# Splitting the first block of each u_b tile five row blocks ahead of use, and placing the u_a rows behind the first gate_b panel

## The diff under test

Two edits, both for the long cores only.

In `LONG_UNITS`, ("gate_b", 1, 0) moves behind the two u_a units. In the second burst the six blocks behind gate_b 0 are now u_a blocks; u_a 1 fills the third, and gate_b 1 comes in the fourth. With it the turns change places: diff 0 and diff 1 stand behind tile 3, and the turn of gate_b 1 behind tile 4.

In `ranks`, the step of (u_b, n, 0), n from 1 to 15, is overwritten: it is the fifth row block from the end of the burst that stands ahead of tile n, or the first one where the burst has fewer (the one ahead of tile 1 has four). (u_b, n, 1) stays where it is.

```diff
--- before.py
+++ after.py
@@ -73,7 +73,7 @@
 BETWEEN = [("gate_a", 0, 0), ("gate_a", 1, 0), ("mix", 0, 0), ("gate_b", 1, 0), ("mix", 1, 0), *(("m_a", p, 0) for p in range(PANELS)),
            ("gate_b", 2, 0), *(("proj_a", p, 0) for p in range(PANELS)), ("m_b", 0, 0), ("gate_b", 3, 0), *(("m_b", p, 0) for p in range(1, PANELS)),
            *(("proj_b", p, 0) for p in range(PANELS))]
-LONG_UNITS = [("gate_b", 0, 0), ("gate_b", 1, 0), ("u_a", 0, 0), ("u_a", 1, 0), ("gate_a", 0, 0), ("gate_a", 1, 0), ("mix", 0, 0), ("gate_b", 2, 0), ("mix", 1, 0),
+LONG_UNITS = [("gate_b", 0, 0), ("u_a", 0, 0), ("u_a", 1, 0), ("gate_b", 1, 0), ("gate_a", 0, 0), ("gate_a", 1, 0), ("mix", 0, 0), ("gate_b", 2, 0), ("mix", 1, 0),
               *(("m_a", p, 0) for p in range(PANELS)), ("gate_b", 3, 0), *(("proj_a", p, 0) for p in range(PANELS)), *(("m_b", p, 0) for p in range(PANELS)),
               *(("proj_b", p, 0) for p in range(PANELS))]
 LAST = [("proj_b", p, 1) for p in range(PANELS)] + [("out", p, 0) for p in range(PANELS)]
@@ -86,6 +86,7 @@
 RECUR = {"decay_parts": 1, "gated": 1, "less": 2, "root": 4, "decay": 5, "drive": 7, "scan": 7, "y_b": 8}
 OUT_EARLY = 4
 ROW_TICK = 0.06
+SPLIT_AHEAD = 5
 GATES_AT = {(1, 3): 0} | {(n + 1, 1): n for n in range(1, DT - 1)}
 WITH_N = {"small_hi": -3, "small_load": -1, "copy_ub": 0, "conv": 0.12, "conv_split": 0.36, "gate_tanh": 2, "decay_parts": 2, "gated": 2, "less": 3, "root": 3,
           "decay": 4, "drive": 4, "scan": 5, "y_b": 6}
@@ -276,6 +277,10 @@
         others = [j for j, b in enumerate(self.blocks) if b[0] != "u_b"]
         made = {j: begins[ub_blocks[k - 1]] if k else 0 for k, j in enumerate(ub_blocks) if self.is_split[j]}
         made |= {j: begins[others[k - AHEAD]] if k >= AHEAD else 0 for k, j in enumerate(others) if self.is_split[j]}
+        if self.r.halves:
+            for n in range(1, DT):
+                burst = [i for i in range(self.at["u_b", n - 1, UB_TICKS - 1], self.at["u_b", n, 0]) if self.steps[i][0] == "row"]
+                made[self.at["block", "u_b", n, 0]] = burst[max(len(burst) - SPLIT_AHEAD, 0)]
         self.splits, self.split_rank = [[] for _ in self.steps], {}
         for k, j in enumerate(sorted(made, key=lambda j: (made[j], j))):
             self.splits[made[j]].append(j)
```

## What the kernel has to compute

```python
proj = jnp.einsum('btd,de->bte', x, w_in)
u_a, gate_a, u_b, gate_b, m_a, m_b = jnp.split(proj, cuts, axis=-1)
# branch a: window means of u_a (2, 4, 8, 16 rows), minus u_a, mixed by group
y_a = mixed_a * jax.nn.silu(gate_a)
# branch b: 4-tap convolution of u_b, two block-diagonal gates, a recurrence
a = jnp.exp(log_a)
b = jnp.sqrt(-jnp.expm1(2.0 * log_a)) * (i * xc).astype(f32)
_, h = lax.associative_scan(_lin_combine, (a, b), axis=1)
y_b = h * jax.nn.silu(gate_b)
merged = (g_a * jnp.einsum('btc,cd->btd', y_a, w_proj_a)
          + g_b * jnp.einsum('btc,cd->btd', y_b, w_proj_b))
out = jnp.einsum('btd,de->bte', merged, w_out)
y = _layernorm(DEEPNORM_ALPHA * x.astype(f32) + out.astype(f32), ln_g, ln_b)
```

## The kernel as it stood

| | us |
|---|---|
| median of 3 runs | 474.91 (471.47 to 480.61) |
| the profiled execution | 474.03 |
| its slowest core's span (core 2) | 472.2 |
| PE busy | 427.4 (91%) |
| DVE busy | 249.6 (53%) |
| ACT busy | 182.7 (39%) |
| POOL busy | 35.8 (8%) |
| read from HBM | 135.96 MB, 289 GB/s over the span |

### Profiler output for the unedited kernel

One profiled execution on the slowest core, in us unless ns is written; L12 is line 12 of the kernel. 1 busy time (PEld: TensorE's weight loads), 2 busy tenths in 40 slices (PEclk: granted clock), 3 DMA queues, 4 the chain that ended last, 5 costly groups with the idle time before them and its releaser, 6 DMA issues.

```text
span 472.2 us, 5096 instructions; the slowest of 8 cores (451.1 to 472.2 us)
## 1 busy us (share of the span) xinstructions
PE 427.4 (91%) x1780; PEld 237.4 (50%) x1780; DVE 249.6 (53%) x369; ACT 182.7 (39%) x244; POOL 35.8 (8%) x68
## 2 busy tenths in 40 slices
PE   7779929999999999999999999999999998699950
PEld 3447317356384747473847465655656473123200
DVE  3626374517236455647384665647372946553424
ACT  3612434314243545353345453544536442421100
POOL 1310100000001000001011010100000000000002
PEclk9999978999999999999999999999999999979995
DMA  7999999891986989999999999999999999999922
GB/s 210 324 344 328 309 345 324 229 323 58 285 284 196 316 283 303 273 314 253 315 326 339 340 319 306 344 340 316 330 306 314 295 324 340 342 324 326 339 69 49
DMA packets 40019, 137.01 MB, mean 290 GB/s; under 512 B 4787, under 2 KB 7075, under 8 KB 39730
## 3 DMA queue, kind: packets, MB, share of 16 engines
q1 hardware_dynamic: 37106, 131.82, 86.6%
q10 hardware_dynamic: 2480, 3.11, 2.2%
q0 software_dynamic: 400, 1.67, 1.4%
HBM read 135.96 MB, written 0.62 MB: 289 GB/s over the span
## 4 chain that ended last, share of the span: by engine, by line
PE 74%; DMA 12%; DVE 6%; SPq 3%; ACT 2%; issue 2%; DVEq 0%; ACTq 0%
PE ps L648 28%; PE ps L589 12%; PE ps L590 11%; PE ps L591 11%; PE ps L643 6%; DMA sb_all_raw<-ub_w 5%; DMA sb_long_tail_raw<-row_w 4%; DMA sb_all_raw<-long_x 3%; PE ps L601 2%; PE ps L602 2%; PE ps L603 2%; SPq L542 1%; SPq L534 1%; PE ps L693 1%; DVE sb_long_conv_x L916 1%
## 5 line engine op out<-in xcount | busy, mean ns | idle before, releaser
L589 PE MATMUL ps<-sb_long_x_s,sb_long_hi 128*128 128x512 f32 x256 | 105.1, 410 | 7.8 <-DVE sb_long_x_s L867 5.0
L590 PE MATMUL ps<-sb_long_x_s,sb_long_hi 128*128 128x512 f32 x256 | 102.2, 399 | 0.0
L591 PE MATMUL ps<-sb_long_x_s,sb_long_lo 128*128 128x512 f32 x256 | 102.1, 399 | 0.0
L648 PE MATMUL ps<-sb_all_raw,sb_long_x_own 128*64 128x512 f32 x448 | 100.3, 595 | 0.0
L589 PEld LDWEIGHTS ps<-sb_long_x_s,sb_long_hi 128*128 128x128 f32 x256 | 48.8, 190 | 33.8 <-issue 10.0
L648 PEld LDWEIGHTS ps<-sb_all_raw,sb_long_x_own 128*64 128x64 f32 x448 | 32.4, 137 | 58.8 <-issue 58.4
L867 DVE TENSOR_TENSOR sb_long_lo<-sb_all_raw,sb_long_hi 128x1024 fp32r<-128x1024 f32 x32 | 39.0, 1218 | 30.9 <-ACT sb_long_hi L720 30.8
L591 PEld LDWEIGHTS ps<-sb_long_x_s,sb_long_lo 128*128 128x128 f32 x256 | 48.8, 191 | 11.8
L590 PEld LDWEIGHTS ps<-sb_long_x_s,sb_long_hi 128*128 128x128 f32 x256 | 48.8, 191 | 10.9 <-issue 0.2
L932 DVE SCALAR_TENSOR_TENSOR sb_long_gx<-sb_long_i_tanh,sb_long_conv_x 128x512 f32<-128x512 f32 x16 | 11.1, 692 | 67.9 <-ACT sb_long_i_tanh L762 67.9
L761 ACT ACTIVATE sb_long_r_tanh<-ps,sb_long_bias_ri 128x512 f32<-128x512 f32 x16 | 11.0, 689 | 84.4 <-PE ps L603 79.8
(11 more groups left out here) (106 smaller groups left out, 421.1 us busy)
## 6 DMA issues: line engine op xcount, KB each, us to landing
sb_all_raw<-row_w SPq DMA_DIRECT2D x190, 512.0 KB, 13.4
sb_all_raw<-ub_w SPq DMA_DIRECT2D x32, 512.0 KB, 12.7
sb_long_tail_raw<-row_w SPq DMA_DIRECT2D x18, 512.0 KB, 15.9
sb_all_raw<-long_x SPq DMA_DIRECT2D x8, 512.0 KB, 9.1
sb_long_small_raw<-lru_w ACTq DMA_DIRECT2D x15, 128.0 KB, 6.4
sb_long_pool_w<-pool_w ACTq DMA_DIRECT2D x1, 1024.0 KB, 12.9
sb_long_bias<-b_merge SPq DMA_DIRECT2D x8, 128.0 KB, 11.2
sb_long_tanh_a<-ln_g POOLq DMA_DIRECT2D x1, 512.0 KB, 6.5
```

Of the source, the lines that this page charges most:

```text
L589: pe.matmul(out, hi, b.x_s[:, k, 0:r.u], start=k == 0, stop=False)
L590: pe.matmul(out, hi, b.x_s[:, k, r.u:], start=False, stop=False)
L591: ins = pe.matmul(out, lo, b.x_s[:, k, 0:r.u], start=False, stop=k == DT - 1)
L648: ins = pe.matmul(out, x, w, start=begin, stop=end)
```

## On the chip

Faster: a run takes 2.7% less time than it did.

The changed kernel takes 459.86 us in the median of four executions (459.36 to 461.05), against 474.2 for the kernel before (four executions, the three of the table above among them): a ratio of 0.9729, 95% interval 0.9706 to 0.9752, so 2.7% faster. The profiled execution took 459.61 us. In two later sets, each on one chip, the ratio came out as 0.9757 (0.971 to 0.9805) and 0.973 (0.9704 to 0.9756). Some executions fall into a slower state whatever the kernel, so ratios, and the times of the experiments with eight blocks ahead and with the late pool_w load, are taken from the undisturbed ones alone, and a ratio can differ by some tenths of a per cent from the quotient of two medians.

A forecast was written before the change was run, and what follows sets the result against it. PE was taken to set the pace, with its 9.7 us gate_tok wait the target. Core 2's terms -9.66 - 2.6 - 0.6 + 0.6 = -12.3; slowest span 460 to 461 plus 1.8 gave 462 us, range 458 to 470.

The forecast's parts named there:

- case forecast: Whole kernel: the expected outcome, 462 us, in a band of 458.5 to 465, chance 0.62.
- Step 1: Split of (u_b, 2, 0) moved later: landing stays at 54.66, gate_tok ready at 59.0 us; with later transposes, -9.66 us.
- Step 2: Transposes of gate_b 0: six u_a blocks pull 5.2 us of work ahead, PE arrives about 63.4, whole stall goes, -9.66.
- Step 3: After the transposes' stall, 68.4 to 74.2 us: high clock instead of 0.51, -2.6 us.
- Step 4: Tile 0: copy_ub 0 goes ahead of the split of (u_b, 1, 0), so the gates need not wait, -0.6 us.
- Step 5: Ahead of tile 1: ACT's four loads, pool_w last, take bandwidth from (u_b, 1, 0), +0.6 us.
- Step 6: Later tiles: first split five row blocks before use, 0.7 us to spare ahead of tile 8, cost 0.
- The carry: To the kernel's end: the weight stream can make up 12 us, with 19.2 us of room against 12.3.
- The floor: Core 7, short program: gains on the long cores count until they come down to its span, 451.1 us.
- chain-late rival: Before the transposes: gate_tok still at 68.3, 4.9 us of stall and the slow clock stay, 469 us, chance 0.10.
- slower rival: Thirteen tiles: late splits put lo 1.5 us behind PE in each, 19.5 against 12.3, 481 us, chance 0.08.
- stream rival: Last stage: weight stream does not catch up; 468 us with half the gain lost, 474 with all, chance 0.13.

The follow-up runs named there:

- the first experiment: Changed kernel with the splits moved but the old burst order (gate_b 1 directly behind gate_b 0): 465.76 us, ratio 0.9762 to the kernel before.
- the last experiment: Changed kernel with (u_b, 1, 0) asked for two row blocks earlier and ACT's pool_w load issued at that block's step: 463.08 us, ratio 0.9723.

## Looking back

### Why the prediction came out as it did

The forecast was 462 us, with 461.0 for the slowest span; measured were 459.86 and 457.7. The case forecast is the one that happened, but larger than summed: on core 2 -14.5 in place of -12.3, on core 3 -14.9 in place of -11.0. As a ratio the forecast (462 of 474.91, 0.9728) meets the measured 0.9729, and that much is luck, since the sum of the terms was 2.2 and 3.9 us off on the two cores.

- Step 1, gate_tok 4.3 us behind the landing: 4.2. That the landing would not change was wrong: it came at 55.90 in place of 54.66 on core 2, and 0.8 us later in the mean over the seven cores, so gate_tok came at 60.1 and not 59.0. Why it moved stays open; the cover was large enough for it.
- Step 2, five us of u_a cover: PE came to the transposes at 62.16 (63.4 forecast), with no stall. What the cover is for I had wrong in the first experiment: I looked at the transposes alone, while tile 2's lo, one step ahead, is what PE would meet first.
- Step 3, the clock back at 68.4 to 74.2: right, 1.00 against 0.51. The sign that went with it, full clock from 36 to 390 us, was missed in two places: core 0 has 0.78 from 36 to 38, and core 2 has 0.67 from 384 to 388, while the kernel before has 1.00 on that core from 360 to 412. Steps 1 to 3 together were 12.3 us. PE was 1.64 us ahead at the start of the second burst (46.72 against 48.36) and 14.0 at 200 us, so they brought 12.4.
- Step 4, the gates' wait gone: right. Its return with the split of tile 1 at its old place shows it, though not in the time.
- Step 5, +0.6 for ACT's loads: not there. On core 2 the block did land 0.86 us later (31.48 against 30.62), but in the mean over the seven cores it landed at 30.9 in both kernels, and issuing pool_w later moved nothing either. By equal turns between the queues, as the Trainium skill has it (DMA: Bandwidth & Descriptors, Queues, rings and completion order), it would have been 1.2, if pool_w had been under way early enough. It was not: on core 2 its issue took from 29.86 to 30.46, and the block landed at 31.48, so 1.0 us was left and not 2.4. The estimate of the time for which the two overlap failed, which says nothing against the rule.
- Step 6, the late splits: the spare ahead of tile 8 is 0.8 us (lo ends at 208.98, PE starts at 209.76), 0.7 forecast. That is thin, as two blocks fewer show. DVE and PE on core 2:

```profile
207.75 1.23 DVE L872 TENSOR_TENSOR sb_long_lo<-sb_all_raw,sb_long_hi 128x1024 fp32r<-128x1024 f32 x1 [0.25 <-ACT sb_long_hi L725]
...
209.76 0.50 PE L594 MATMUL ps<-sb_long_x_s,sb_long_hi 128*128 128x512 f32 x1
```

- The carry: right for this size. The 19.2 us of room was an upper bound, though. 14.4 us went through on core 2, and the 2.0 more that the last experiment gave PE brought no earlier landing on core 5, and 0.8 us in the mean over the cores.
- The floor: I took it that a gain counts until the long cores come down to 451.1, core 7's span. That floor moved. On the chip of the last set core 7 took 453.9 us in the mean of eleven executions of the kernel before and 458.1 in six of the changed one, with the same program. No run shows why.

What the sum did not have: the slow clock around tile 1. In the kernel before each of the seven long cores has one such fall between 30 and 52 us, worth 1.7 us on each (the length of the slow stretch times what is missing to 1.00). On cores 1, 2, 4 and 6 it follows the wait for (u_b, 1, 0), on cores 0, 3 and 5 the gates' wait of 2.01 to 2.24 us, which the change removes. In the changed kernel's profile it is left on cores 0, 4 and 6. Before and after on core 2:

```profile
34.00:42.00 8.00, 7.38 (x27) 5.54 (x26) 4.20 (x6) 2.17 (x3) 0.19 (x1) 0.84 0.99 323
```

```profile
34.00:42.00 8.00, 8.00 (x35) 6.46 (x36) 6.56 (x18) 1.58 (x2) 0.00 (x0) 1.00 0.99 337
```

Of the 1.64 us ahead of the second burst, the gates' wait is 0.6, and tile 1 began 0.85 later than before (33.92 against 33.07), so this clock is worth 1.9 us by difference. On core 3 it is the fall behind the gates' wait that has gone, as the prediction allowed for in words but not in its sum. Before and after:

```profile
42.00:50.00 8.00, 7.58 (x26) 6.00 (x27) 5.07 (x19) 3.32 (x6) 0.00 (x0) 0.79 1.01 329
```

```profile
42.00:50.00 8.00, 8.00 (x36) 4.39 (x35) 4.46 (x9) 5.59 (x9) 1.11 (x2) 1.00 0.99 322
```

The 0.84 behind the 2.70 us wait was there to be read before; the sum took both as unchanged. Part of the gain is chance: repeats of the changed kernel show the fall on some cores and not on others. The last 0.4 us came in the last stage.

The chain-late rival is what the u_a rows alone give, 0.9908, at 2.1 to 4.6 us of stall where it had 4.9. The slower rival was priced at 1.5 us per tile, 19.5 in all, 481; with one block ahead, and not with five, it is real, at 1.3 per tile and 480.75. The stream rival did not bite at 14 us, and of the 2.0 us that the last experiment gave PE on top of that 1.2 did not reach the last landing.

### What to carry to other kernels

When an in-order engine waits for a transfer at the head of its queue, price the work behind it and not the wait: on core 2 4.2 us were the landing and 5.4 the work that had to run after it, and putting that work in front took both, while ACT's own wait grew. What was left of PE's wait, up to 3.5 us for tile 2's own split, needed cover of another kind, here the longer u_a rows. An early issue point has an optimum with two sides: too early and the wait is in front of others' work, too late and the consumer waits; read the spare per use (0.8 us here) before moving it. And once a stall is gone, the next one may be worth little, when a second resource has been running along almost full (a DMA share of 0.98 here), or when another core's span is close.

### What the runs showed that I had not expected

The clock did not fall by the length of a wait alone. At the transposes and ahead of tile 2 it fell during or behind each wait of 3.2 to 9.7 us. Behind shorter ones it went both ways. In the profile of the changed kernel core 0 waited 2.37 us ahead of tile 1 and has a mean clock of 0.82 from 34 to 42 us, and core 3 waited 2.38 us and has 1.00. With the u_a rows alone core 5 waited 2.21 us and the mean clock from 58 to 74 us was 0.89, core 0 waited 2.07 and had 1.00; with eight blocks ahead core 4 waited 3.00 us and kept 1.00. At tile 1 the repeat of the changed kernel had 0.79 from 34 to 42 us on core 0 behind 2.94 us, and 1.00 on core 1 behind 2.26. So the length of the wait does not decide alone; what else does, these runs don't settle.
